# A hybrid decoder layer on eight cores: transposes of normalised rows and of probabilities by DMA, and the mask of five tiles on VectorE

**Profile.** How to read it: one execution, slowest core, us unless ns; L and a number is a source line. 1 busy time by engine, 2 the same in 40 slices (tenths; PEclk the granted TensorE clock), 3 DMA queues, 4 the chain that set the end, 5 groups by cost and what they waited for, 6 DMA issues and landing times.

```text
span 2620.3 us, 40341 instructions; the slowest of 8 cores (2600.7 to 2620.3 us)
## 1 busy us (share of the span) xinstructions
PE 2431.6 (93%) x13725; PEld 1142.1 (44%) x13725; DVE 1181.7 (45%) x2017; ACT 997.1 (38%) x2041; POOL 217.7 (8%) x535
## 2 busy tenths in 40 slices
PE   4999875799999999999999999999999999999898
PEld 2444332454444444444444444444444444444343
DVE  1112246222654645445544645445554645457422
ACT  3112255321454524344334524344434524355311
POOL 2001112010001000100001000100001000100100
PEclk9999876899999999999999999999999999999999
DMA  9959886675725537354737537354735537343551
GB/s 222 215 84 144 145 183 110 160 146 177 225 75 177 162 122 215 118 163 137 222 100 208 156 123 220 115 167 137 218 105 173 157 110 236 100 150 117 139 147 59
DMA packets 109703, 402.37 MB, mean 154 GB/s; under 512 B 14080, under 2 KB 15008, under 8 KB 109120
## 3 DMA queue, kind: packets, MB, share of 16 engines
q1 hardware_dynamic: 98576, 351.78, 43.5%
q0 software_dynamic: 10208, 46.14, 12.5%
q10 hardware_dynamic: 720, 1.87, 0.3%
HBM read 399.92 MB, written 59.51 MB: 175 GB/s over the span
## 4 chain that ended last, share of the span: by engine, by line
PE 86%; ACT 5%; issue 3%; DVE 3%; DMA 2%; POOL 1%; SPq 0%; ACTq 0%; DVEq 0%; POOLq 0%
PE ps L788 45%; PE ps L823 23%; PE ps L896 5%; PE ps L867 4%; PE psb L571 2%; PE psb L612 2%; PE ps L591 1%; ACT xn L996 1%; DMA x_s<-x_sample 1%; PE ps L595 1%; PE ps L627 1%; ACT junk L983 1%; DMA xs<-mem_prompt 1%; PE ps L841 1%; ACT P L1020 1%
## 5 line engine op out<-in xcount | busy, mean ns | idle before, releaser
L788 PE MATMUL ps<-xnT,ring 128*128 128x512 bf16 x5632 | 1262.5, 382 | 3.3 <-DVE xnT L1284 1.8
L788 PEld LDWEIGHTS ps<-xnT,ring 128*128 128x128 bf16 x5632 | 541.1, 98 | 647.7 <-issue 36.3
L823 PE MATMUL ps<-ring,gT 128*128 128x512 bf16 x2640 | 583.7, 380 | 0.0
L823 PEld LDWEIGHTS ps<-ring,gT 128*128 128x128 bf16 x2640 | 255.6, 98 | 302.3 <-issue 5.8
L1179 ACT ACTIVATE th<-ps 128x512 f32<-128x512 f32 x264 | 158.1, 599 | 454.1 <-PE ps L788 439.2
L1498 DVE SCALAR_TENSOR_TENSOR th<-th,ps 128x512 f32<-128x512 f32 x264 | 181.4, 687 | 285.2 <-ACT th L1179 284.2
L1299 DVE TENSOR_TENSOR tmp<-ps,gpost 128x1024 f32<-128x1024 f32 (+1 forms) x99 | 121.0, 1223 | 356.5 <-ACT junk L1006 353.1
L1006 ACT ACTIVATE junk<-ps 128x1024 bf16<-128x1024 f32 (+1 forms) x99 | 101.3, 1023 | 460.7 <-PE ps L823 366.8
L1608 POOL TENSOR_TENSOR small<-small,cols 128x1 f32<-128x1 f32 (+1 forms) x200 | 40.4, 202 | 2123.4 <-ACT junk L1006 1459.2
L1502 DVE SCALAR_TENSOR_TENSOR gT<-th,ps 128x512 bf16<-128x512 f32 x264 | 181.7, 688 | 67.6 <-PE ps L788 52.9
L1020 ACT ACTIVATE P<-ps,soft 128x256 bf16<-128x256 f32 (+1 forms) x360 | 165.2, 474 | 93.3 <-DVE soft L1321 39.7
(11 more groups left out here) (221 smaller groups left out, 1611.5 us busy)
## 6 DMA issues: line engine op xcount, KB each, us to landing
ring<-scr_i SPq DMA_DIRECT2D x308, 512.0 KB, 7.6
ring<-scr_o SPq DMA_DIRECT2D x143, 512.0 KB, 5.5
ring<-scr_m SPq DMA_DIRECT2D x42, 512.0 KB, 7.4
x_res<-x_prompt SPq DMA_DIRECT2D x32, 512.0 KB, 15.6
y_prompt<-x_res SPq DMA_DIRECT2D x32, 512.0 KB, 2.7
ring<-scr_z SPq DMA_DIRECT2D x28, 512.0 KB, 5.6
xs<-x_prompt SPq DMA_DIRECT2D x24, 512.0 KB, 7.1
ring<-w_ffn_in POOLq DMA_DIRECT2D x22, 512.0 KB, 23.1
```

Source lines behind the costliest of these rows:

```text
L788: m = pe.matmul(ps[:, b, :], lhsT=slab(use(fi, ti), p)[:, kc % 4, k:k + 128], rhs=buf[:, kc, :], start=kc == 0, stop=kc == 7)
L823: m = pe.matmul(ps[:, b, :], lhsT=g_at(fi, ti, fc)[:, s * 128:(s + 1) * 128], rhs=slab(use(fi, ti), p)[:, fc % 2, half * 512:(half + 1) * ...
```

**Starting point.**

| What | Value |
|---|---|
| Time, median of three | 2654.91 us (2613.4 to 2883.97) |
| Profiled execution | 2622.36 us; span of its slowest core 2620.3 us |
| Busy share of the span | TensorE 93%, VectorE 45%, ScalarE 38%, GpSimd 8% |
| Chain that ended last | TensorE 86%, ScalarE 5%, issue 3%, VectorE 3%, DMA 2% |
| From 1270 to 1605 us (335 us) | TensorE 328.9, VectorE 177.6, ScalarE 140.2 us busy; granted clock 1.00; DMA share 0.60 |
| From 300 to 600 us (300 us) | TensorE 239.7 us busy; granted clock 0.81 |
| TensorE's transposes of normalised rows (L571) | waited 79.0 us for ScalarE's scaled rows (26 times), 27.0 us for VectorE (8 times) |
| In the mixer behind 1390 us | two such waits, of 2.45 and of 2.28 us |
| A square on ScalarE (L1006), the gain on VectorE (L1284) | 1023 ns, 1222 ns each |
| Copy of transposed probabilities, ScalarE (L1033) | 1013 ns each, x96 |

**Computes.**

```python
x = x + 0.5 * rms_norm(swiglu(rms_norm(x, ln_ffn1_pre), w_ffn1_in, w_ffn1_out), ln_ffn1_post)
xn = rms_norm(x, ln_mix_pre)
q_swa, k_swa, v_swa, q_mem, x_rnn, g_rnn = split(xn @ w_in)
o_swa = softmax over a band of 128 keys back, with a sink     # 8 heads of 64, 2 key heads
o_mem = softmax(q_mem k_mem / 8) v_mem                        # 4 heads, 256 memory rows
o_rnn = rg_lru(causal_conv(x_rnn)) * gelu(g_rnn)
x = x + rms_norm(concat(o_swa, o_mem, o_rnn) @ w_out, ln_mix_post)
x = x + 0.5 * rms_norm(swiglu(rms_norm(x, ln_ffn2_pre), w_ffn2_in, w_ffn2_out), ln_ffn2_post)
```

**Change tried.** Three things are changed. Normalised rows (all of FFN 2's norm, the mixer's from tile 1 and FFN 1's from tile 2, except the decode rows) are transposed by a DMA from ScalarE's queue straight into the operand buffer, where VectorE multiplies the gain in place. In tiles 2 to 6 the probabilities go the same way, all 128x1024 at once. In these tiles the mask is added by VectorE to the scores in PSUM, ahead of the maxima. Points of some events are moved with it.

```diff
@@ -273,7 +275,7 @@
 
     DENSE = ([0, 2, 4, 6, 9, 11, 13, 15, 18, 20, 22, 24], (4, 3, 1, 0), ((1, 3, 5, 7, 8, 9, 10, 12), (12, 13, 14, 16, 17, 19, 20, 21)))
-    LOOSE = ([5 * u for u in range(12)], (5, 4, 1, 0), ((8, 9, 11, 12, 13, 16, 18, 21), (33, 34, 36, 37, 38, 41, 43, 46)))
+    LOOSE = ([5 * u for u in range(12)], (5, 2, 1, 0), ((8, 9, 11, 12, 13, 16, 18, 21), (33, 34, 36, 37, 38, 41, 43, 46)))
     ALONE = (list(range(12)), (3, 2, 1, 0), ((1, 2, 3, 4, 5, 6, 7, 8), (7, 8, 9, 10, 11, 12, 13, 14)))
     weave([("MP", 0, 0, g) for g in (10, 12, 14)] + [("AP", 0, 0, k) for k in range(12)], 0, *ALONE)
...
@@ -290,7 +292,7 @@
         after = ("MEM", 0, 0, 0) if ti == 0 else ("MP", 0, 0, 0) if ti == 1 else ("MO", 0, ti - 1, 0)
         for s in range(3):
-            norm(("F", 0, ti, 25 + 2 * s), ("F", 0, ti, 26 + 2 * s), ("F", 0, ti, 27 + 2 * s) if s < 2 else after, "mx", ti, s)
+            norm(("F", 0, ti, 25 + 2 * s), ("F", 0, ti, 26 + 2 * s), ("F", 0, ti, 27 + 2 * s) if s < 2 else after if ti < 2 else ("MO", 0, ti - 1, 1), "mx", ti, s)
         for fi in range(2):
             for s in range(4):
...
@@ -302,14 +304,14 @@
             norm(("MP", 0, 0, 1), ("MP", 0, 0, 2), ("MP", 0, 0, 4), "mx", 1, 3)
         else:
-            norm(("MO", 0, ti - 1, 1), ("MO", 0, ti - 1, 2), ("MO", 0, ti - 1, 3), "mx", ti, 3)
+            norm(("MO", 0, ti - 1, 1), ("MO", 0, ti - 1, 2), ("MO", 0, ti - 1, 4), "mx", ti, 3)
         for s in range(4):
             AT["MO", 0, ti, s + 1].append(("post", "mx", ti, s))
         if ti < NTILES - 1:
             mp = [("MP", 0, ti + 1, g) for g in range(16)]
-            norm(("MO", 0, ti, 3), ("MO", 0, ti, 4), mp[2], "f2", ti, 0)
-            norm(("MO", 0, ti, 4), mp[0], mp[4], "f2", ti, 1)
-            norm(mp[0], mp[1], mp[7], "f2", ti, 2)
+            norm(("MO", 0, ti, 3), ("MO", 0, ti, 4), mp[5], "f2", ti, 0)
+            norm(("MO", 0, ti, 4), mp[0], mp[6], "f2", ti, 1)
+            norm(mp[0], mp[1], mp[8], "f2", ti, 2)
             norm(mp[2], mp[3], mp[10], "f2", ti, 3)
         else:
...
@@ -356,6 +358,19 @@
             b = 1 - b
 
+    def by_dma(kind, ti, s):
+
+        return ti != S and (kind == "f2" or (kind == "mx" and ti > 0) or (kind == "f1" and ti > 1))
+
+    def xnT_before(kind, ti):
+
+        uses = list(XBUF)
+        n = uses.index((kind, ti))
+        k, t = [u for u in uses[:n] if XBUF[u] == XBUF[kind, ti]][-1]
+        if k == "mem":
+            return proj_mm, ("mem", 3)
+        return (proj_mm, (("g", 1), t)) if k == "mx" else (up_mm, (0 if k == "f1" else 1, t, NFC - 1))
+
 
     SEQ = []
...
@@ -512,9 +527,21 @@
         return (ti, u - 1) if u else (ti - 1, 11 if ti > 1 else 10)
 
+    def p_by_dma(ti):
+
+        return 1 < ti < NTILES - 1
+
+    def p_taken(eng, ti, u):
+
+        (pt_in if p_by_dma(ti) else pt_mm).wait_ge(eng, (ti, u))
+
     def unit_chunks(u):
         kind, s, j = unit(u)
         return slice(2 * j, 2 * j + 2) if kind == "swa" else slice(4, 6)
+
+    def masked_later(ti, u):
+
+        return 1 < ti < NTILES - 1 and unit(u)[0] == "swa"
 
     def first_block(ti, u):
...
@@ -565,6 +592,8 @@
             pn = rows(ti)
             no = pre_no(key)
+            if by_dma(*key):
+                return
             banks.claim(pe, "psb", (xnT_done, key))
             xn_done.wait_ge(pe, key)
...
@@ -587,13 +616,13 @@
 
                 m0 = 128 if first_block(ti, u) else 0
-                for kv in range(2):
+                for kv in range(0 if masked_later(ti, u) else 2):
                     pe.matmul(ps[:, sb_ + kv, 0:512 - m0], lhsT=ident[:], rhs=mask[:].rearrange("p a b c -> p (a b c)")[:, m0:512], start=True, stop=False)
                 for cl in range(2):
...
                         pr = slice(kv * 64, (kv + 1) * 64)
                         m = pe.matmul(ps[:, sb_ + kv, cl * 256:cl * 256 + s * 128 + 256 - k0], lhsT=mixT[pr, 2 * j + cl, tc], rhs=kT[pr, k0:s * 128 + 256],
-                                      start=False, stop=cl == 1)
+                                      start=masked_later(ti, u), stop=cl == 1 or masked_later(ti, u))
             else:
                 if u == 2:
...
@@ -615,7 +646,9 @@
             kind, s, j = unit(u)
             banks.claim(pe, 6, (o_done, (ti, u)))
-            pt_done.wait_ge(pe, (ti, u))
+            (pt_in if p_by_dma(ti) else pt_done).wait_ge(pe, (ti, u))
+
+            PTv = PT[:].rearrange("p (h b q) -> p b h q", h=4, b=2) if p_by_dma(ti) else PT[:].rearrange("p (b h q) -> p b h q", h=4, b=2)
             if kind == "swa":
                 g = ti * 4 + s
...
@@ -991,10 +1023,19 @@
             rstd_done.wait_ge(act, ("pre",) + key)
             old = pre_before(key, 2)
-            if old:
+            if old and by_dma(*old):
+                tr_in[no % 2].wait_ge(act, old)
+            elif old:
                 tr_mm.wait_ge(act, old)
             a = act.activation(out=xn[no % 2][0:pn], in_=x_of(key)[0:pn], func=AF.Copy, scale=r[0:pn])
             xn_done.then_inc(a, key)
+            if by_dma(*key):
+
+                last, event = xnT_before(kind, ti)
+                last.wait_ge(act, event)
+                xn_done.wait_ge(act, key)
+                a = act.dma_start_transpose(out=xnT[XBUF[kind, ti]][:, :, s * 128:(s + 1) * 128], in_=xn[no % 2][:])
+                tr_in[no % 2].then_inc(a, key, 16)
 
         def post(kind, ti, s):
...
@@ -1024,6 +1065,11 @@
                 a = act.activation(out=soft[:, k, 2, :], in_=soft[:, k, 2, :], func=AF.Exp)
                 exp_done.then_inc(a, (ti, u, "sink"))
+
+        def send_p(ti, u):
+            nz_done.wait_ge(act, (ti, u))
+            pv_mm.wait_ge(act, (ti, u - 1) if u else (ti - 1, 11))
+            pt_in.then_inc(act.dma_start_transpose(out=PT[:].rearrange("p (c q) -> p c q", c=8), in_=P[:].rearrange("p h k -> p (h k)")), (ti, u), 16)
 
         def take_p(ti, u):
...
@@ -1161,6 +1207,8 @@
                 elif ev[0] == "sq":
                     root(*ev[1:])
+                elif ev[0] == "pt" and p_by_dma(ev[1]):
+                    send_p(*ev[1:])
             for ev in AT[p]:
                 if ev[0] == "qk":
...
@@ -1274,14 +1322,18 @@
         def take_xnT(kind, ti, s):
             key = (kind, ti, s)
-            tr_mm.wait_ge(dve, key)
             pn = rows(ti)
             if ti == S:
...
                 dst = xnT[XBUF[kind, ti]][:, :, s * 128:(s + 1) * 128]
             gain = bass.AP(cst, PRE_GAIN[kind] * 8, [[65, 128], [1, 8], [0, pn]])
-            i = dve.tensor_tensor(out=dst, in0=psb[:].rearrange("p (k c) -> p k c", k=8)[:, :, 0:pn], in1=gain, op=ALU.mult)
+            if by_dma(*key):
+                tr_in[pre_no(key) % 2].wait_ge(dve, key)
+                i = dve.tensor_tensor(out=dst, in0=dst, in1=gain, op=ALU.mult)
+            else:
+                tr_mm.wait_ge(dve, key)
+                i = dve.tensor_tensor(out=dst, in0=psb[:].rearrange("p (k c) -> p k c", k=8)[:, :, 0:pn], in1=gain, op=ALU.mult)
             xnT_done.then_inc(i, key)
 
...
@@ -1318,6 +1370,11 @@
             sb_ = score_bank(ti, u)
             sc = ps[:, sb_:sb_ + 2, :].rearrange("p a (b w) -> p a b w", b=2)[:, :, :, 0:w]
+            if masked_later(ti, u):
+                whole = ps[:, sb_:sb_ + 2, :]
+                i = dve.tensor_tensor(out=whole, in0=whole, in1=bass.AP(mask, 0, [[512, 128], [0, 2], [1, 512]]), op=ALU.add)
+                max_done.then_inc(i, (ti, u, "mask"))
+                max_done.wait_ge(dve, (ti, u, "mask"))
             i = dve.tensor_reduce(out=halves(soft[:, k, 0, :]), in_=sc, axis=AX.X, op=ALU.max, negate=True)
             if kind == "swa":
...
@@ -1483,11 +1540,14 @@
                     s_norm()
                     s_conv()
-                elif ev[0] == "tr":
+                elif ev[0] == "tr" and not by_dma(*ev[1:]):
                     take_xnT(*ev[1:])
             for ev in AT[p]:
                 if ev[0] == "post":
                     post(*ev[1:])
+            for ev in AT[p]:
+                if ev[0] == "tr" and by_dma(*ev[1:]):
+                    take_xnT(*ev[1:])
 
         def in_slot(fi, ti, fc):
```

More of the change, by code:

```diff
@@ L205, in emit @@
     tr_mm = sig("tr_mm")
+    tr_in = [sig("tr_in%d" % i) for i in range(2)]
     xnT_done = sig("xnT_done")
@@ L225, in emit @@
     pt_mm = sig("pt_mm")
+    pt_in = sig("pt_in")
     pt_done = sig("pt_done")
@@ L607, in p_transposes @@
         def p_transposes(ti, u):
+            if p_by_dma(ti):
+                return
             banks.claim(pe, "psb", (pt_done, (ti, u)))
@@ L627, in pv @@
                         m = pe.matmul(ps[kv * 64:(kv + 1) * 64, 6, 0:256], lhsT=vr[:, slot, kv * 64:(kv + 1) * 64],
-                                      rhs=PT[:, i * 512 + kv * 256:i * 512 + (kv + 1) * 256], start=i == 0, stop=i == len(blocks) - 1)
+                                      rhs=PTv[:, i, 2 * kv:2 * kv + 2, :], start=i == 0, stop=i == len(blocks) - 1)
             else:
@@ L633, in pv @@
                             h = cm * 2 + pm
```

(7 more changed lines are left out.)

**Outcome.** New time over old: 1.0613, so slower.

The changed kernel took 2776.36 us in the median of four runs (2763.01 to 2785.51). Against the kernel before the ratio is 1.0613, with a 95% interval of 1.0582 to 1.0643: slower by 6.1%, where 2546 us had been forecast.

A forecast was written before the change was run, and what follows sets the result against it. TensorE was taken to bound the middle tiles; 86 us of its work would leave, new chain and vanished waits about cancel, and 10 us was allowed for late transfers: from 2622 us to 2546 us, between 2490 and 2660.

The forecast's parts named there:

- 86 us less work on TensorE: TensorE, mainly middle tiles: removed probability transposes 27 us, mask matmuls 21 us, transposes of normalised rows 38 us.
- the ordering that was forecast: Whole kernel: changed kernel faster than before; over 2% faster 0.55, within 2% 0.23, slower 0.22.
- the forecast gain: Whole kernel: 86 us off TensorE, 10 us allowed for late transfers, from 2622 us to 2546 us.
- the time of a late transfer, and how many are late: Transposing transfers: no row for 256 KB; a 512 KB load lands in 7.6 us; 10 us allowed for late ones.
- the some 8 us that a unit of attention leaves: Attention units: three slots of 3.55 us, less some 2.5 us until the transfer is sent.
- the 10 us: Whole kernel: allowance for transposing transfers that land late.
- The strongest way to the other side: Attention: transfers crowd with weights, land in 11 us, hold TensorE 3 us in 60 units; about 2715 us; slower 0.22.
- The mask's pass on VectorE: Scores in tiles 2 to 6: VectorE adds the mask in an estimated 1.2 us.
- The chain ahead of each projection: End of each mixer: square, residual and gain hold the next projection about 4.7 us, 28 us for six tiles.
- the two waits that went away: Same mixer: TensorE's waits of 2.45 us for scaled rows and 2.28 us go, about offsetting the new chain.
- 48 had been forecast: Tiles 2 to 6, TensorE: 60 units of probability transposes (27 us) and 40 masks (21 us) removed.

**Why the prediction was wrong.**

The forecast was 2546 us, 86 us less work on TensorE and almost no new wait; measured were 2776 us, 6.1% more than before.

**The main cause.** The transposing transfers collide with bursts of weight loads on the shared DMA engines, and the in-order lists of ScalarE and VectorE hand the delay on to TensorE. With the repeated weight loads cut to an eighth the changed kernel took 1.0061 of the kernel before, in place of 1.0613, while the same cut did nothing to the kernel before (1.0006). With the early norms also back on TensorE one run took 2589.1 us, beside 2614.0 of the kernel before: the ordering that was forecast, and about a third of the forecast gain.

**The step that failed: the time of a late transfer, and how many are late.** The forecast had no row for a 256 KB transposing transfer. It took 7.6 us, the median landing of a 512 KB weight load, as a bound, set it against the some 8 us that a unit of attention leaves, and allowed 10 us in the whole kernel for late ones. The typical transfer keeps that bound: 3.1 us by itself, 5.3 us in the median of the norms' and 3.9 us in that of the probabilities'. The sum went wrong by the few that meet a burst, and the norms' were allowed none. Behind a burst of weight loads a transfer lands in 16 to 19 us, and the first four of the kernel, beside the converting loads that GpSimd issues, in 21 to 37. In place of the 10 us, TensorE waited 52 us for probabilities, 116.8 us ahead of six projections (28 had been forecast there) and 77 us in four places early in the kernel.

Why a late transfer is so late shows in the packets. A transfer of 128x1024 moves 1056 packets of about 250 bytes, 66 on each DMA engine, and in a burst each takes its turn with a weight packet of 3.7 KB: in the profile of the changed kernel 378 packets of the one queue and 378 of the other in the same 4 us. With weight packets of 2 KB it was 612 and 610, and the first two transfers of one burst landed in 14.1 and 13.5 us, in place of 16.9 and 15.8; with at most three loads queued transfers landed in about 6. The Trainium skill, in "DMA: Bandwidth & Descriptors", section "Queues, rings and completion order", says that each DMA engine goes round-robin between its queues by whole packets; the trace agrees, 378 to 378. Another page of the Trainium skill, "Advanced Engine Details and Errata", section "X-Bar Transpose (TRN2)", says that transposing DMAs are as fast as regular ones; in the burst that begins at 1795 us the 256 KB took 16.9 and 15.8 us, where its 512 KB loads had a median of 11.0 us (nine of them).

**Where the loss lies.** Of the 158 us by which the profiled execution grew, 74 lie ahead of tile 2's projections, 73 in the five tiles behind (14.6 us each) and 10 at the end. The early part is in the main a collision with the first loads of the weights, which GpSimd issues and which convert them, rather than with the repeated ones. With the repeated loads cut to an eighth tile 2's projections still started at 864 us, and with the early norms also back on TensorE at 801, where the kernel before has 817 (805 with the same cut). That the early transfers meet GpSimd's loads is read from the packets (352 to 352 in 10 us); the loads themselves were not varied.

**The bursts stood in the trace before.** The sync engine issued 11 loads of 512 KB between 1389.4 and 1395.7 us, just when the mixer's last norms are scaled, since the last output block of an FFN frees the buffers of its weights together:

```profile
1389.40 3.12 SPq L1722 DMA_DIRECT2D ring<-scr_m  x6
1392.56 3.10 SPq L1722 DMA_DIRECT2D ring<-scr_i  x5
```

Nobody was waiting for them then. The median of 308 landings hides these places; the norms' transfers were put right into them.

**The strongest way to the other side was named, and mis-shaped.** The forecast said that the transfers might crowd with the weights, land in 11 us and cost 3 us in each of 60 units of attention, 180 us. The cause was right. But only one unit in each of five tiles met a burst, with waits of 9.4 to 11.0 us, 52 us in all with some short ones. The larger share came from the norms. With the probabilities alone by DMA the kernel took 1.0111, so that the norms' transfers, with the order of their events, are worth about 5 of the 6.1%. Not every long wait is such a collision: of the 28.4 us ahead of the last tile's FFN 2, 22.9 stayed with the weight loads cut, and the kernel before waits 14.0 us there.

**What was right.** TensorE's work fell by 72.5 us in the changed kernel, of 86 forecast. The mask's pass on VectorE takes 1.23 us, as estimated from passes over as many elements. The chain ahead of each projection (the last block's square, gain and residual, then the gain on the transposed rows) had been put at 4.7 us; with the weight loads cut the wait is 5.65 to 5.68 us in five of the six tiles, and it does take the place of the two waits that went away. A middle tile then takes 286.9 us in place of 295.6. That is less than the 15 us of removed work: TensorE's busy time fell by 13.8 us a tile and its idle time grew by 5.1 us; 13.5 us in all went to waits for probabilities.

**The clock adds to each wait.** In full stream the granted clock is 1.00, 2.4 GHz. Behind a wait of 11 us it is 0.64 in the mean of the next 6 us, behind one of 27 us 0.61 in the next 4, part of the stretch at 1.2 GHz; then it is back at 1.00. The first eight matmuls of a projection take 3.36 us from start to start of the next line after a wait of 16 us, and 1.7 us in the kernel before: about 1.7 us more. For the dozen long waits from tile 2 on that makes some 20 us, an estimate.

```profile
1372.00:1378.00 6.00, 6.00 (x24) 0.64 1.03 406
1378.00:1382.00 4.00, 4.00 (x20) 1.00 0.25 99
...
1520.00:1524.00 4.00, 3.78 (x20) 0.61 0.05 9
```

These are stretches of the changed kernel: from and to, length, TensorE's busy time and count, granted clock, DMA share, GB/s. Two waits end at 1372 and at 1520 us.

**What stays open.** With the probabilities alone by DMA TensorE's busy time fell by 31.9 us in five tiles, where 48 had been forecast; the clock behind the five waits explains some 9 us of the 16 (an estimate from the matmuls behind one of them, about 1.8 us longer than in the stream), and the rest was not followed up. The run with the early norms back has no interval.

**What to carry to other kernels.**

Before moving work from a busy engine to DMA, look up what the DMA queues hold at the very points where the transfers would be issued: a mean share of 0.60 and a median landing are no bound where loads come in bursts. In these runs a transfer in many small packets paid one foreign packet per own packet while a burst lasted, so count its packets, not only its bytes. And where an engine's list is strictly in order, put the step that takes the transfer's result behind everything that does not need it.

**What the runs showed of the hardware that was not expected.**

Issuing a 128x1024 transposing transfer holds ScalarE for 1.23 us in most places. Where the one before it was still under way it took 5.54, 16.07 and 27.98 us in the changed kernel, during which ScalarE did nothing else. That is not so every time: of three transfers issued in one burst (1798, 1806 and 1817 us) the second took 5.54 us to issue and the third 1.85, each with the one before it still under way; what decides it is not shown.

```profile
346.08 27.98 ACTq L1037 DMA_TRANSPOSE xnT<-xn  x1
374.16 0.37 ACT L1259 ACTIVATE kvout<-ps 16x256 f32<-16x256 f32 x1 [28.16 <-issue]
```

The size of the other queue's packets counts: in the one tile where two copies of 1 MB from DRAM to DRAM joined the weights, 43 packets of the sync engine's queue moved 1.31 MB in 4 us (1501 to 1505 us) and 41 packets of the transposing queue got through in that time. That tile's two transfers landed after 28.0 and 26.5 us, in place of 16.9 and 15.8 in a burst of weight loads alone.

```profile
q1 hardware_dynamic: 43, 1.31, 105.4%
q10 hardware_dynamic: 41, 0.01, 1.1%
```
